# Splitting the adaLN modulation matmul and moving its later weight tiles into the S5 phase

## The edit

The modulation runs in two parts. Ahead of half 0, only tiles 0 to 3 are multiplied; they make the vectors for the first LayerNorm. The barrier stands before that part now, and none behind it. Tile 4 is loaded at the start as before, tiles 5 to 11 are put into the list behind the two `w_in` tiles of half 0. Their matmuls, with those of tile 4, are issued in half 0 just before the scan, into a bank outside 0 to 3, and the result is taken from PSUM behind the scan. Later readers wait for it under the name `mod2`.

```diff
-    wp.plan([(("ada", wt), w_ada, 0, 1024, 512 * wt, 512) for wt in range(12)])
+    wp.plan([(("ada", wt), w_ada, 0, 1024, 512 * wt, 512) for wt in range(5)])
...
         op("act", lambda h: h.activation(out=cTb[:], in_=cT[:], func=AF.Silu), r=[B("cT")], w=[B("cTb")])
+        kb.barrier()
+
+    def mod_part(tiles, j0, nj, modB):
         bk, bkB = kb.bank()
-        for wt in range(12):
+        for wt in tiles:
             wv, wb = wp.get(("ada", wt))
             for mm in range(4):
...
             wp.release(("ada", wt))
+        return bk, bkB
...
+    bk_, bkB_ = mod_part(range(4), 0, 16, B("mod"))
+    mod_evac(bk_, bkB_, 0, 16, B("mod"))
...
-        kb.barrier()
...
-    wp.plan(half_plan(0))
+    hp0 = half_plan(0)
+    wp.plan(hp0[:2] + [(("ada", wt), w_ada, 0, 1024, 512 * wt, 512) for wt in range(5, 12)] + hp0[2:])
...
             with ExitStack() as rsc:
                 W = 64 * nseq
+                if hf == 0:
+                    while kb.nbank % 8 < 4:
+                        kb.nbank += 1
+                    mbk, mbkB = mod_part(range(4, 12), 16, 32, B("mod2"))
                 pst = [kb.ps[i] for i in range(4)]
...
                 for c in range(CS):
...
+                if hf == 0:
+                    mod_part2_evac(mbk, mbkB)
```

More of the change, by code:

```diff
@@ L349, in to_feature_major @@
                                                              func=AF.Identity, scale=scale_ap[:, ct, v:v + 1], bias=bias_ap[:, ct, v:v + 1]),
-                   r=[bkB, B("mod")], w=[dstB_fn(tb // 4)])
+                   r=[bkB, B("mod"), B("mod2")], w=[dstB_fn(tb // 4)])
     def ld(dst, src, bname, q="sp", **kw):
@@ L652, in _build @@
         cut(1)
+    cTb = sb("cTb", [128, 8, 2], BF16)
     with ExitStack() as sc:
         cT = sb("cT", [128, 8, 2], F32, sc)
-        cTb = sb("cTb", [128, 8, 2], BF16, sc)
         for v in range(2):
@@ L664, in _build @@
                 j = wt * 4 + mm
+                c0 = 2 * (j - j0)
                 for k in range(8):
-                    op("pe", lambda h, k=k, mm=mm, j=j: h.matmul(bk[:, 2 * j:2 * j + 2], lhsT=wv[:, k, mm * 128:(mm + 1) * 128], rhs=cTb[:, k, :],
-                                                                 start=(k == 0), stop=(k == 7)),
+                    op("pe", lambda h, k=k, mm=mm, c0=c0: h.matmul(bk[:, c0:c0 + 2], lhsT=wv[:, k, mm * 128:(mm + 1) * 128], rhs=cTb[:, k, :],
+                                                                  start=(k == 0), stop=(k == 7)),
@@ L668, in _build @@
                        r=[wb, B("cTb")], w=[bkB], inc=(k == 7))
             wp.release(("ada", wt))
[L670 to L673, removed]
@@ L674, in _build, with mod_evac @@
-        op("dve", lambda h: h.tensor_scalar(out=mder[:, 1], in0=modT[:, 32:40, :], scalar1=1.0, scalar2=None, op0=ALU.add), r=[B("mod")], w=[B("mod")])
+        return bk, bkB
+    def mod_evac(bk, bkB, j0, nj, modB):
+        op("dve", lambda h: h.tensor_tensor(out=modT[:, j0:j0 + nj, :], in0=bk[:, 0:2 * nj].rearrange("p (j v) -> p j v", v=2),
+                                            in1=badaT[:, j0:j0 + nj].unsqueeze(2).broadcast_to([128, nj, 2]), op=ALU.add),
+           r=[bkB, B("badaT")], w=[modB])
@@ L675, in _build, with mod_part2_evac @@
+    bk_, bkB_ = mod_part(range(4), 0, 16, B("mod"))
+    mod_evac(bk_, bkB_, 0, 16, B("mod"))
+    op("dve", lambda h: h.tensor_scalar(out=mder[:, 0], in0=modT[:, 8:16, :], scalar1=1.0, scalar2=None, op0=ALU.add), r=[B("mod")], w=[B("mod")])
+    def mod_part2_evac(bk, bkB):
+        mod_evac(bk, bkB, 16, 32, B("mod2"))
+        op("dve", lambda h: h.tensor_scalar(out=mder[:, 1], in0=modT[:, 32:40, :], scalar1=1.0, scalar2=None, op0=ALU.add), r=[B("mod2")], w=[B("mod2")])
         op("dve", lambda h: h.tensor_tensor(out=mder[:, 2], in0=modT[:, 16:24, :], in1=boutT[:].unsqueeze(2).broadcast_to([128, 8, 2]), op=ALU.mult),
-           r=[B("mod"), B("boutT")], w=[B("mod")])
+           r=[B("mod2"), B("boutT")], w=[B("mod2")])
@@ L677, in _build @@
         op("dve", lambda h: h.tensor_tensor(out=mder[:, 3], in0=modT[:, 40:48, :], in1=b2T[:].unsqueeze(2).broadcast_to([128, 8, 2]), op=ALU.mult),
-           r=[B("mod"), B("b2T")], w=[B("mod")])
-        kb.barrier()
-    dump("modT", modT[:], ["mod"])
+           r=[B("mod2"), B("b2T")], w=[B("mod2")])
     cut(0)
-    assert not wp.issued
     wp.free = [i for i in wp.free if i < NW]
@@ L1045, in _build @@
                         op("act", lambda h, m=m, th=th: h.activation(out=tmT[th][:, m, :], in_=bk[:], func=AF.Identity, scale=gt1[:, m, v:v + 1], bias=gt1b[:, m, v:v + 1]),
-                           r=[bkB, B("mod")], w=[B("tmT", th)])
+                           r=[bkB, B("mod2")], w=[B("tmT", th)])
                 wp.release((hf, "out", 0))
@@ L1117, in _build @@
                     op("act", lambda h, m=m, th=th: h.activation(out=fTl[th][:, m, :], in_=bk[:], func=AF.Identity, scale=gt2[:, m, v:v + 1], bias=gt2b[:, m, v:v + 1]),
-                       r=[bkB, B("mod")], w=[B("fT", th), B("vT", 0), B("vT", 1), B("hT", 0), B("hT", 1)])
+                       r=[bkB, B("mod2")], w=[B("fT", th), B("vT", 0), B("vT", 1), B("hT", 0), B("hT", 1)])
                 wp.release((hf, "w2", m))
```

## The computation

```python
def adaln(cvec, w, b):
    m = jax.nn.silu(cvec) @ w + b            # w is 1024 x 6144
    return m.reshape(cvec.shape[0], N_MOD, 1, D_MODEL)

def trunk_layer(x, mod, s0_f, s0_b, grid_w, lp):
    h = layer_norm(x) * (1.0 + mod[:, 1]) + mod[:, 0]
    tm, sf, sb = token_mixer(h, s0_f, s0_b, grid_w, lp)   # S5 scan, pooling, gates, w_out
    x = layer_norm(DEEPNORM_ALPHA * x + mod[:, 2] * tm, lp['ln1_g'], lp['ln1_b'])
    h2 = layer_norm(x) * (1.0 + mod[:, 4]) + mod[:, 3]
    f = jnp.square(jax.nn.relu(h2 @ lp['w_mlp1'] + lp['b_mlp1'])) @ lp['w_mlp2'] + lp['b_mlp2']
    x = layer_norm(DEEPNORM_ALPHA * x + mod[:, 5] * f, lp['ln2_g'], lp['ln2_b'])
    return x, sf, sb
```

## Where the time went without the edit

| | |
|---|---|
| median of the 2 timed runs | 2647.02 us (2619.67 to 2674.36) |
| profiled execution, its own time | 2529.25 us |
| span of its slowest core (core 7) | 2528.1 us |
| spans of the 8 cores | 2505.7 to 2528.1 us |
| PE busy | 1223.7 us (48%) |
| DVE busy | 1101.5 us (44%) |
| ACT busy | 710.6 us (28%) |
| share of the last chain: PE, DVE, DMA, issue | 42%, 27%, 12%, 10% |
| DMA `wsl<-w_ada` in the last chain | 2% of the span |

### One profiled run, no edit

The page is one execution under the profiler, slowest core; times in us unless marked ns, Lnnn a source line. Parts: engine busy times, 40 slices in busy tenths (PEclk is TensorE's granted clock), DMA queues, the critical chain, the costliest instruction groups (busy, mean ns, idle before and its releaser), DMA issues.

```text
span 2528.1 us, 26325 instructions; the slowest of 8 cores (2505.7 to 2528.1 us)
## 1 busy us (share of the span) xinstructions
PE 1223.7 (48%) x6669; PEld 684.0 (27%) x6669; DVE 1101.5 (44%) x2810; ACT 710.6 (28%) x1499; POOL 81.1 (3%) x84
## 2 busy tenths in 40 slices
PE   0003323127202788933999426200048877269991
PEld 0003222124101443421444213200034333134441
DVE  0087788021793232254320440699942322623106
ACT  0101111063341121244421154344422112544111
POOL 1000000000000000000010000000000000000100
PEclk9955565557655588966999757655557889579995
DMA  9401010871101134451586420200021247227612
GB/s 135 44 9 39 37 42 38 119 153 29 49 1 54 51 59 67 80 121 67 68 83 76 107 100 11 67 1 1 1 75 42 42 67 134 83 67 84 68 17 100
DMA packets 197269, 157.19 MB, mean 62 GB/s; under 512 B 112768, under 2 KB 170624, under 8 KB 197120
## 3 DMA queue, kind: packets, MB, share of 16 engines
q0 software_dynamic: 125696, 76.94, 22.9%
q1 hardware_dynamic: 71424, 78.58, 9.9%
HBM read 204.92 MB, written 27.53 MB: 92 GB/s over the span
## 4 chain that ended last, share of the span: by engine, by line
PE 42%; DVE 27%; DMA 12%; issue 10%; ACT 6%; SPq 2%; DVEq 1%; ACTq 0%; POOL 0%; POOLq 0%
PE psb L1099 9%; PE psb L1115 9%; DVE psb L831 7%; DVE X L453 4%; PE psb L934 2%; ACT vT L348 2%; ACT hT L348 2%; PE psb L733 2%; PE psb L1004 2%; PE psb L1013 2%; PE psb L1007 2%; SPq L112 2%; DVE rts L831 2%; DMA wsl<-w_ada 2%; PE psb L1042 2%
## 5 line engine op out<-in xcount | busy, mean ns | idle before, releaser
L1099 PE MATMUL psb<-vT,wsl 128*128 128x512 bf16 x1024 | 226.0, 384 | 32.6 <-issue 32.6
L1115 PE MATMUL psb<-hid,wsl 128*128 128x512 bf16 x1024 | 221.3, 379 | 0.6 <-DVE hid L1106 0.6
L1106 DVE TENSOR_TENSOR hid<-rl 128x512 bf16<-128x512 f32 x128 | 88.6, 692 | 186.1 <-ACT rl L1104 158.8
L888 PE MATMUL psb<-U,s5w 128*128 128x128 bf16 x128 | 36.7, 287 | 273.0 <-DMA s5w<-wyb_d 273.0
L831 DVE TENSOR_TENSOR psb<-psb,ZS 64x64 f32<-64x64 f32 (+1 forms) x640 | 152.8, 272 | 8.2 <-DVE psb L831 1.3
L1099 PEld LDWEIGHTS psb<-vT,wsl 128*128 128x128 bf16 x1024 | 101.2, 99 | 156.9 <-issue 39.2
L1115 PEld LDWEIGHTS psb<-hid,wsl 128*128 128x128 bf16 x1024 | 100.1, 98 | 121.9 <-issue 1.5
L1104 ACT ACTIVATE rl<-psb,b1T 128x512 f32<-128x512 f32 x128 | 88.0, 687 | 143.2 <-DVE hid L1106 123.2
L1134 DVE SCALAR_TENSOR_TENSOR rtile<-xsl,psb 128x512 f32<-128x512 f32 x32 | 21.0, 684 | 235.7 <-PE psb L1132 219.6
L843 ACT ACTIVATE ZS<-psb 64x64 bf16<-64x64 f32 (+1 forms) x320 | 80.0, 250 | 150.7 <-DVE psb L831 127.5
L844 ACT ACTIVATE ZS<-psb 64x64 bf16<-64x64 f32 (+1 forms) x320 | 80.0, 250 | 49.2 <-DVE psb L831 3.3
(11 more groups left out here) (240 smaller groups left out, 2465.3 us busy)
## 6 DMA issues: line engine op xcount, KB each, us to landing
wsl<-w POOLq DMA_DIRECT2D x32, 1024.0 KB, 10.6
xsl<-xin SPq DMA_DIRECT2D x32, 512.0 KB, 7.0
wsl<-w_in POOLq DMA_DIRECT2D x14, 1024.0 KB, 11.9
wsl<-w_ada POOLq DMA_DIRECT2D x12, 1024.0 KB, 28.6
s5w<-wzt_d SPq DMA_DIRECT2D x16, 512.0 KB, 4.2
s5w<-wyb_d SPq DMA_DIRECT2D x16, 512.0 KB, 4.1
x1s<-x1t SPq DMA_DIRECT2D x16, 512.0 KB, 2.6
xsl<-x1s SPq DMA_DIRECT2D x16, 512.0 KB, 6.3
```

The source lines that it names most:

```text
L1099: op("pe", lambda h, k=k, mm=mm, th=th: h.matmul(bk[:], lhsT=wv[:, k, mm * 128:(mm + 1) * 128], rhs=h2T[:, k, th * 512:(th + 1) * 512], st ...
L1106: op("dve", lambda h, m=m, th=th: h.tensor_tensor(out=hid[:, m, th * 512:(th + 1) * 512], in0=r_[:], in1=r_[:], op=ALU.mult), r=[rB], w=[B ...
L1115: op("pe", lambda h, k=k, wv=wv, th=th: h.matmul(bk[:], lhsT=wv[:, k, :], rhs=hid[:, k, th * 512:(th + 1) * 512], start=(k == 0), stop=(k ...
```

## Forecast, written ahead of the run

The prediction took the kernel as bound by DMA where the change acts: 53.3 us off the path, less 5 us (3 for tile loads, 2 for small instructions), gives 48 us, from 2647 us to about 2597 us; range 2480 to 2640 us.

## Measured

Run time went down by 2.4%.

| | before | after |
|---|---|---|
| median of all timed runs | 2595.49 us (10 runs) | 2489.59 us (12 runs) |
| lowest | 2534.5 us | 2477.84 us |
| ratio of the undisturbed runs | 1 | 0.9763 (95% interval 0.9717 to 0.9809) |
| profiled execution: span of the slowest core | 2528.1 us | 2478.9 us |
| profiled execution: median span of the 8 cores | 2518.2 us | 2462.8 us |

The kernel became faster by 2.4%, with an interval of 1.9 to 2.8%; whether it is more than 2% stays open. The medians of all timed runs are not to be subtracted: some executions of any kernel here run with a lower clock on one die and take up to some 150 us more, and the ratio leaves those out.

The account below looks back on a forecast made before the run.

Parts of the forecast that it names:

- main step: Between half 0's silu and first token load: token loads start right behind the silu, so 53.3 us come off the path.
- The 46.3 us: Modulation behind the silu: two stretches of waiting on w_ada in the chain, 17.72 and 28.54 us, 46.3 us together.
- The first part: Ahead of the first LayerNorm: four loaded tiles' matmuls, about 4 us, hide behind the token load of 10.28 us.
- The moved work: Half 0's scan: eight tiles' matmuls, about 8 us, and three tiles' load waits fall where TensorE and DMA queues idle.
- The charge of 5 us: Given back: 3 us for two w_ada tiles that may overlap the s5w loads, 2 us for small VectorE instructions.
- the two outcomes given about the same chance: Whole kernel: faster by over 2%, chance 0.48, or within 2%, chance 0.46.
- the same saving: Whole kernel: the saving taken from a run like the profiled execution, 118 us under the timed median, gives 2481 us.
- What would have made it slower: Half 0's S5 inputs and GLU weights: late w_ada tiles triple eight s5w loads, 70 us, giving 2669 us; slower, chance 0.06.

## Afterwards

### Why the prediction was right

**The main step held.** The modulation begins with a silu of the conditioning vectors. The prediction took the way from the end of this silu to the first token load, 53.3 us in one core of the kernel before, as what comes off the path. By the medians of eight cores the first token load is issued 54.0 us earlier, the scan begins 53.9 us earlier, and it is still 54.2 us at the first GLU matmul. The main cause is the modulation's wait for weight tiles: with the loads of tiles 5 to 11 left out and the barrier and all matmuls kept, the kernel took 40 us less (ratio 0.9841, interval 0.9823 to 0.9858), and the way from the silu to the scan of half 0 became 41.1 us shorter, against seven waits of 39.3 us in the trace before. The rest of the 53.9 us is 8.6 us for multiplying four tiles instead of twelve ahead of the LayerNorm, pauses of TensorE between these matmuls included, and 4.2 us for the barrier once the late loads are gone (156.0 less 151.8 us from silu to scan; 3.9 us when it was put back into the change). The 46.3 us that the prediction called waiting on `w_ada` are two tile loads on the last chain, taken from issue to landing; what TensorE waited was 39.3 us. The sum did not use the 46.3 us.

**The barrier was not a cause by itself.** It is tempting to read the change as a barrier removed. With the barrier alone moved, the kernel took the same time (ratio 1.0001, interval 0.9989 to 1.0012): the token loads came early but slowed the tiles, whose last matmul ended 57.8 instead of 52.5 us behind the silu (medians of eight cores), and VectorE took up the LayerNorm only behind the modulation.

**The first part hides behind the token loads, but only just.** The prediction put four tiles at 4 us under a load of 10.28 us. That load is the fourth of the first four, on which the last chain hangs; the first had landed 4.3 us behind the silu in the kernel after (median of the cores). The matmuls took 3.55 us, their result was taken at 460.67 us, and VectorE then waited 0.61 us for the first tokens and 2.8 us in all up to the fourth block, whose statistics are these:

```profile
469.36 0.69 DVE L312 BATCH_NORM_STATS2 lnst<-xsl 128x6 f32<-128x512 f32 x1 [0.81 <-DMA xsl<-xin]
```

On the other cores these waits add up to 0.1 to 2.6 us, and that is the whole margin. For twelve tiles it is used up: with the barrier moved and the late loads left out, but all twelve multiplied first, the statistics began 16.6 us behind the silu without a wait for tokens.

**The moved work shows no cost in the traces.** The prediction expected eight tiles' matmuls and three tiles' load waits to vanish in the scan. Five tiles were in fact multiplied just ahead of it, in 4.18 us, and three in it. The scan takes 117.6 us before and 117.3 us after, as the medians of eight cores. With the second part left out, neither the way to the scan (144.2 us against 143.4 us) nor the way to the GLU (358.8 against 357.9 us) became shorter. The chain of waits of the kernel after names the moved matmuls with 2.59 us just ahead of the scan; that is a place on the last chain, but the way to the scan is no shorter when they are taken out. The timed runs leave a doubt: without the second part the kernel took 2.4% less than before, the change beside it 1.9% less, and the traces do not show where these 11 us lie.

**The charge of 5 us does not show up in the traces.** The prediction took off 3 us for tile loads that would hold up the S5 weight loads, and 2 us for small instructions. The two tiles issued when the `w_in` tiles were released had landed by 553.7 us, ahead of the first S5 weight load at 567.5 us, so they did not overlap. The S5 loads had a median landing time of 4.6 us before and 3.9 us after, in the stretch from 440 to 640 us of the slowest core, and TensorE's wait for them was 12.2 us before and 12.8 us after, as the medians of eight cores. The four VectorE instructions of the second part take 1.1 us at the scan's end (716.93 to 718.01 us). So from the silu to half 1 some 54 us are gained, not 48. The timed runs, with 49 us in one comparison and some 60 us in the other (an estimate, 2.4% of 2534.5 us), do not tell 48 from 54.

**The size.** 48 us were predicted, at 1.8% of 2647 us, and 1.9% (interval 1.8 to 2.1%), 49 us, were measured when the change was repeated on another occasion beside the kernel before; the first comparison gave 2.4% (1.9 to 2.8%). Both intervals hold 2%, so neither of the two outcomes given about the same chance, more or less than 2% faster, is borne out against the other. The medians of the cores' spans in the two profiled executions differ by 55.4 us.

**The absolute time, and some luck.** The prediction's 2597 us, a slip for 2599 us (2647 less 48), was too high by 107 us because it stood on the two timed runs known at the time, 2619.67 and 2674.36 us. Eight more runs brought the median to 2595.49 us, and 13 runs on the second occasion had one of 2531.21 us, near the profiled execution of 2529.25 us. For the same saving from there the prediction named 2481 us; the profiled execution of the kernel after took 2480.09 us. The choice of the base was wrong, not the mechanism. That the measured median of 2489.59 us lies in the range of 2480 to 2640 us is in part luck: six of its twelve runs took 2477.84 to 2481.51 us, at the very edge of the range and partly below it.

**What would have made it slower.** The prediction supposed for this that late tiles triple the S5 loads and push the GLU's weights behind the scan. Neither occurred: the DMA queues were done with all of it some 65 us before the scan's end (a DMA share of 0.94 from 630 to 650 us, 0.00 from 650 us on, scan's end at 717 us).

### What to carry to other kernels

Ask of every weight that is waited for when its result is first used. Where only a part of a product is needed at once, as two of six modulation vectors here, load and multiply that part alone, and queue the rest behind what the path needs next, to be used in a stage whose trace shows idle queues and an idle engine. Here, moving a barrier was worth nothing while weight transfers were what the stage waited for (ratio 1.0001), because the transfers it let start early competed with those that were waited for; with these waits gone it was worth 4 us. And look at the order of instructions on each engine: work that needs no result of the stage can still stand behind it, as the LayerNorm's statistics did.

### What the runs showed of the hardware

Loads from two issuing engines slow each other. With 2 MB of tokens issued from SP at the start of seven 1 MB tiles issued from POOL, the tiles' last matmul ended 57.8 instead of 52.5 us behind the silu, as the medians of eight cores. And the fourth of the first four token loads had landed 11.1 us behind the silu beside these tiles, but 9.1 us behind it with no tile loads beside it; both kernels issue the token loads right behind the silu.

Weight tiles of 1 MB came to one core every 4.7 to 8.0 us while all eight cores loaded theirs (matmuls of successive tiles from 470.05 to 508.31 us in the kernel before, six steps, 6.4 us each on average).

A long row of small matmuls paused with loads beside it: 384 of them took 10.4 us without a pause on all eight cores with no token loads running, and had pauses of 3.0 us in all (median) with the token loads beside them, the first behind the 142nd matmul on every core. The runs do not show the cause.

Loads beside a scan on VectorE cost it nothing: 19.66 us busy of 20 us at a DMA share of 0.94 as at 0.00, with the same length of the scan within 0.3 us.
